# Sample key pages turned by 32x32 blocks on VectorE, and their scores as 32-row, 16-column products

### Which function is being tuned?

```python
def sample_sparse_attention(q, k_new, v_new, qi, wi, ki_new, ck, cv, cki, page_table):
    ...
    past = n_pages * PAGE_SIZE
    L = past + T
    top = min(TOPK_MAX, L // 4)
    ...
    _, idx = lax.top_k(sc, top)
    ...
    k_sel = jnp.where(in_past, ck[phys, off].astype(k_new.dtype), k_new[bidx, nidx])
    v_sel = jnp.where(in_past, cv[phys, off].astype(v_new.dtype), v_new[bidx, nidx])
    valid = idx <= qpos[None, :, None]
    return sparse_attend(q, k_sel, v_sel, valid)

def sparse_attend(q, k_sel, v_sel, valid):
    s = jnp.einsum('bthd,btkhd->bthk', q, k_sel).astype(jnp.float32) * (HEAD_DIM ** -0.5)
    s = jnp.where(valid[:, :, None, :], s, -jnp.inf)
    p = jax.nn.softmax(s, axis=-1).astype(v_sel.dtype)
    return jnp.einsum('bthk,btkhd->bthd', p, v_sel)
```

### What does the change do?

A pair of key pages (128 tokens by 1024 words) is turned by one VectorE transpose, which turns each block of 32x32 in its place. Each 32-partition group of the result, `KP`, holds the dimensions of 32 tokens of every page. A batch's scores are 64 products with 32 rows (32 of a head's 64 dimensions) and 16 columns (the queries of a pair of heads, of which one half is zero), each over 512 keys, into PSUM banks 0 to 3, one per token group; the queries are laid out for that in `Qr`. These banks also hold the prompt's scores, so a batch's scores are made whole in one of eight chosen rounds (`S_ROUNDS`), and the next round's prompt scores wait until VectorE has read the banks (Z). The scores against the 64 new keys are a step of their own (G). The ring has three banks in all rounds; ScalarE copies everything out of it but G. Two heads' normalisations share one reciprocal. The rows `hk` and `hq` of the later recurrence are loaded behind the last batch's scores, since `KP` lies in their place.

```diff
...
+        KP = at(HN)(NPG * AW).rearrange("p (g w) -> p g w", g=NPG)
+        assert NPG * AW <= KD * NT
...
-        KTb = [xf(HP * 512).rearrange("p (k t) -> p k t", k=HP) for _ in range(2)]
...
-        NKP, NEARLY = 8, 6
-        kpage = [xk(AW) for _ in range(2)] + [xv(AW) for _ in range(4)] + near[:NKP - NEARLY]
-        vpage = near[NKP - NEARLY:]
+        NPAIR_K = 5
+        kpair = [xk(2 * AW)] + near[:NPAIR_K - 1]
+        vpage = [two[:, AW * e:AW * e + AW] for two in near[NPAIR_K - 1:] for e in range(2)]
         NVP = len(vpage)
-        assert 4 * NKP <= 4 * NPG and NVP >= 8 and NVP % 2 == 0
+        assert NVP >= 8 and NVP % 2 == 0
+        KPB = NPG // 2
+        Qr = xv(BS * HP * 4 * 16).rearrange("p (b k e u x q) -> p b k e u x q", b=BS, k=HP, e=2, u=2, x=2)
...
+        S_ROUNDS = [3, 7, 10, 14, 17, 21, 24, 28]
+
+        def smp_part(b):
+
+            keys = [("K", b, p_) for p_ in range(KPB)] if b < BS else []
+            if b == 0:
+                return keys
+            out = []
+            for c in range(n_pch + 1):
+                out += keys[c:c + 1]
+                out += [("P", b - 1, c)] if c < n_pch else []
+                out += [("V", b - 1, c - 1)] if c else []
+            return out + [("M", b - 1, 0)] + keys[n_pch + 1:] + [("O", b - 1, 0)]
 
         def turns(n):
...
             plan += [("R", 2 * m + 1, 0)] if now else []
             some(2)
+            if with_sample:
+                b = S_ROUNDS.index(m)
+                assert not smp_left and not share_left
+                plan += [("S", b, 0), ("G", b, 0)]
             plan += [("E", 2 * m, 0)] if now else []
-            some(1)
+            if not with_sample:
+                some(1)
             plan += [("E", 2 * m + 1, 0)] if now else []
             plan += turns(2 * m - 1) if before else []
-            some(2)
-            plan += [("N", 2 * m, 0), ("N", 2 * m + 1, 0)] if now else []
+            if not with_sample:
+                some(2)
+            plan += [("N", m, 0)] if now else []
+            if with_sample:
+                plan += [("Z", b, 0), ("X", b, 0), ("X", b, 1)]
+                smp_left, share_left = smp_part(b + 1), shares(b + 1)
             some(3)
-        assert given[1] == len(smp_plan)
-
-
...
-            dve = kind == "S" or (kind == "K" and x % 2) or (kind == "T" and x) or kind == "O"
-            return "dve" if dve else "act"
+            return "dve" if e[0] == "G" else "act"
...
+        RINGS = (4, 5, 6)
+        ring_list = list(ring_no)
+        ring_bank_no = {e: RINGS[r % len(RINGS)] for e, r in ring_no.items()}
...
+        def by_group(a, g):
+
+            return a[:, 0:PAST].rearrange("p (n g i) -> p g n i", n=NPG, g=4)[:, g]
...
+            pair_load(0)
...
+            for n in range(1, BS * KPB):
+                if n >= NPAIR_K:
+                    sp.wait_ge(sem("kpages_turned"), n - NPAIR_K + 1)
+                pair_load(n)
...
+            sp.wait_ge(sem("smp_scores"), 4 * BS)
+            for h in range(HH):
+                sp.dma_start(hk[:, h, :], gates_d[slab["hk"] + h]).then_inc(sem("hg_rows"), 16)
+                sp.dma_start(hq[:, h, :], gates_d[slab["hq"] + h]).then_inc(sem("hg_rows"), 16)
+            sp.wait_ge(sem("ring2_full"), ring_no["G", BS - 1, 0] + 1)
...
+                if m - 1 in S_ROUNDS:
+                    pe.wait_ge(sem("smp_kept"), 4 * S_ROUNDS.index(m - 1) + 4)
...
-                elif kind == "K":
-                    n = b * NPG + x
-                    pe.wait_ge(sem(f"kpage_load{n % NKP}"), 16 * (n // NKP + 1))
-                    o = ring2(e).rearrange("p (k t) -> p k t", k=HP)
+                elif kind == "S":
+                    pe.wait_ge(sem("att_max"), 2 * S_ROUNDS[b] + 2)
+                    for a_ in range(4):
+                        mm(bank(a_).rearrange("p (g i) -> p g i", g=NPG),
+                           sel_b[:, b, :, :, :].rearrange("p k h q -> p (k h q)"), by_group(mb_s, a_),
+                           start=True, stop=False, skip_group_check=True)
+                    pe.wait_ge(sem("kpages_turned"), KPB * (b + 1))
+                    if b == 0:
+                        pe.wait_ge(sem("queries_spread"), 1)
+                    for h in range(2):
+                        for u in range(2):
+                            for a_ in range(4):
+                                rows = slice(32 * a_, 32 * a_ + 32)
+                                for k in range(HP):
+                                    d0 = P * k + HD * h + 32 * u
+                                    last = mm(bank(a_)[32 * k:32 * k + 16].rearrange("p (g i) -> p g i", g=NPG),
+                                              Qr[rows, b, k, h, u, :, :].rearrange("p x q -> p (x q)"),
+                                              KP[rows, :, d0:d0 + 32], start=False, stop=True, skip_group_check=True)
+                                if (h, u) == (1, 1):
+                                    last.then_inc(sem("smp_scores"), 1)
+                elif kind == "G":
+                    o = ring2(e)
+                    mm(o[:, 0:NS], sel_b[:, b, :, :, :].rearrange("p k h q -> p (k h q)"), mb_s[:, PAST:SK],
+                       start=True, stop=False, skip_group_check=True)
                     for k in range(HP):
-                        last = tr(o[:, k, :], kpage[n % NKP][:, P * k:P * k + P], ident)
-                    last.then_inc(sem("ring2_full"), 1)
-                elif kind == "S":
-                    c, w = chunks_s[x]
-                    o = ring2(e)
-                    mm(o[:, 0:w], sel_b[:, b, :, :, :].rearrange("p k h q -> p (k h q)"), mb_s[:, c:c + w],
-                       start=True, stop=False, skip_group_check=True)
-                    if x < 4:
-                        for g in range(4 * x + 2, 4 * x + 4):
-                            pe.wait_ge(*ring_kept(("K", b, g)))
-                    if b == 0 and x == 0:
-                        pe.wait_ge(sem("queries_spread"), 1)
-                    for k in range(HP):
-                        keys = KTb[x % 2][:, k, :] if x < 4 else KT[:, k, SEQ:NT]
-                        last = mm(o[32 * k:32 * k + 32, 0:w], Qz[:, k, b, :, :].rearrange("p h q -> p (h q)"), keys,
-                                  start=False, stop=True, skip_group_check=True)
+                        last = mm(o[32 * k:32 * k + 32, 0:NS], Qz[:, k, b, :, :].rearrange("p h q -> p (h q)"),
+                                  KT[:, k, SEQ:NT], start=False, stop=True, skip_group_check=True)
                     last.then_inc(sem("ring2_full"), 1)
                 elif kind == "P":
...
+            run(V.memset(Qr, 0.0), ch)
+            for h in range(2):
+                for u in range(2):
+                    r0 = 64 * h + 32 * u
+                    src = qT[r0:r0 + 32, :, SEQ:NT].rearrange("p k (b q) -> p b k q", b=BS)
+                    for a_ in range(4):
...
-                    nk, q = P * (att_steps[b][0] + 1), b % 4
-                    dve.wait_ge(sem("att_exp"), b + 1)
-                    run(V.reciprocal(rinv[:, q:q + 1], rsum[:, q:q + 1]), ch)
-                    p_ = Pp[b % NPP][:, 0:nk]
-                    run(V.tensor_scalar(p_, p_, rinv[:, q:q + 1], None, ALU.mult), sem("att_normed"))
+                    nk, q = P * (att_pairs[b][0] + 1), 2 * b % 4
+                    dve.wait_ge(sem("att_exp"), 2 * b + 2)
+                    run(V.reciprocal(rinv[:, q:q + 2], rsum[:, q:q + 2]), ch)
+                    for h in range(2):
+                        p_ = Pp[(2 * b + h) % NPP][:, 0:nk]
+                        run(V.tensor_scalar(p_, p_, rinv[:, q + h:q + h + 1], None, ALU.mult), sem("att_normed"))
+                elif kind == "K":
+                    n = KPB * b + x
+                    dve.wait_ge(sem(f"kpage_load{n % NPAIR_K}"), 32 * (n // NPAIR_K + 1))
+                    if b >= 1 and x == 0:
+                        dve.wait_ge(sem("smp_scores"), 4 * b)
+                    run(V.transpose(KP[:, 2 * x:2 * x + 2, :].rearrange("p g w -> p (g w)"), kpair[n % NPAIR_K]),
+                        sem("kpages_turned"))
+                elif kind == "Z":
+                    for a_ in range(4):
+                        dve.wait_ge(sem("smp_scores"), 4 * b + a_ + 1)
+                        run(V.tensor_scalar(by_group(Psm, a_), bank(a_).rearrange("p (g i) -> p g i", g=NPG), -1.0,
+                                            HUGE, ALU.mult, ALU.min, accum_out=smx[:, a_:a_ + 1]), sem("smp_kept"))
+                    ring_copy(dve, run, V.tensor_copy, ("G", b, 0))
                 elif (kind, x) == ("X", 0):
                     run(V.tensor_reduce(snm, smx[:, 0:5], AX.X, ALU.min), sem("smp_max"))
                 elif kind == "M":
...
```

More of the change, by code:

```diff
@@ L231, in hybrid_layer @@
         smx, srs, (snm, sri) = xf(8), xf(2), [xf(1) for _ in range(2)]
-        n_near = (Z - Y - 3 * SEQ - 2 * SEQ - 2 * HP * 512 - PTC * 512 - SK - P - 28) // AW
-        near = [xf(AW) for _ in range(n_near)]
```

(117 more changed lines are left out.)

### Where does the old version spend its time?

One profiled execution on the slowest core, in us unless ns is written; L12 is line 12 of the kernel. 1 busy time (PEld: TensorE's weight loads), 2 busy tenths in 40 slices (PEclk: granted clock), 3 DMA queues, 4 the chain that ended last, 5 costly groups with the idle time before them and its releaser, 6 DMA issues.

```text
span 1500.1 us, 28877 instructions
## 1 busy us (share of the span) xinstructions
PE 1444.8 (96%) x10644; PEld 1306.9 (87%) x10644; DVE 925.6 (62%) x1670; ACT 494.0 (33%) x916; POOL 524.9 (35%) x548
## 2 busy tenths in 40 slices
PE   8999999999999999999999999988989999998999
PEld 8988999999999999999867666667888998887897
DVE  5348632799999999700176666657984566138222
ACT  5336533122233111112256666662016312333010
POOL 6422252345533223626022222221553354225030
PEclk9999999999999999999999999999989999999999
DMA  7021242132333323121287788864025543223111
GB/s 233 1 85 46 64 132 80 45 102 73 102 118 131 102 73 130 57 71 60 73 299 251 262 289 280 288 215 165 2 86 168 177 149 104 83 79 102 46 36 43
DMA packets 116942, 183.67 MB, mean 122 GB/s; under 512 B 24961, under 2 KB 75202, under 8 KB 116802
## 3 DMA queue, kind: packets, MB, share of 16 engines
q1 hardware_dynamic: 100930, 146.16, 29.2%
q0 software_dynamic: 11264, 34.61, 6.9%
q10 hardware_dynamic: 4608, 1.05, 0.3%
HBM read 147.95 MB, written 33.83 MB: 121 GB/s over the span
## 4 chain that ended last, share of the span: by engine, by line
PE 84%; DVE 7%; ACT 3%; issue 3%; POOL 2%; DMA 0%; ACTq 0%; SPq 0%; DVEq 0%; POOLq 0%
PE PS L1161 32%; PE PS L1238 7%; PE PS L1589 4%; PE PS L1588 4%; PE PS L1587 4%; PE PS L1202 4%; PE PS L1168 3%; PE PS L1381 2%; PE PS L1343 2%; PE PS L1395 2%; PE PS L1373 2%; PE PS L1417 2%; PE PS L1364 2%; PE PS L1443 2%; ACT buf L1873 1%
## 5 line engine op out<-in xcount | busy, mean ns | idle before, releaser
L1161 PE MATMUL PS<-hn_hi,w_two 128*128 128x384 f32 (+1 forms) x1632 | 396.1, 326 | 0.0
L1161 PEld LDWEIGHTS PS<-hn_hi,w_two 128*128 128x128 f32 x1632 | 287.7, 188 | 0.0
L1161 PE MATMUL PS<-hn_lo,w_two 128*128 128x384 f32 (+1 forms) x816 | 266.2, 326 | 0.0
L2104 DVE TENSOR_SCALAR_CACHE_REDUCE buf<-buf,buf 128x384 f32<-128x384 f32 (+6 forms) x224 | 243.4, 1152 | 1.1
L983 POOL TENSOR_TENSOR w_two<-buf,w_two 128x512 fp32r<-128x512 f32 (+1 forms) x153 | 222.3, 1453 | 12.1
L977 POOL CAST w_two<-buf 128x2048 fp32r<-128x2048 f32 (+2 forms) x43 | 75.9, 1766 | 412.0 <-DMA buf<-in_w_in_dram 141.6
L744 POOL DMA_DIRECT2D buf<-in_cache_v_dram x128 | 72.7, 568 | 234.9 <-PE PS L1417 127.4
L1161 PEld LDWEIGHTS PS<-hn_lo,w_two 128*128 128x128 f32 x816 | 153.2, 188 | 0.0
L2161 DVE CUSTOM_DVE_ANT_0 buf<-PS,buf 128x1024 f32<-128x1024 f32 (+7 forms) x64 | 48.5, 758 | 144.6 <-PE PS L1343 109.4
L1873 ACT ACTIVATE buf<-PS 128x512 f32<-128x512 f32 (+4 forms) x200 | 101.6, 508 | 100.1 <-PE PS L1373 65.8
L1587 PE MATMUL PS<-w_two,mix_hi 128*128 128x256 f32 (+1 forms) x352 | 119.9, 341 | 7.1 <-POOL w_two L983 5.2
(11 more groups left out here) (308 smaller groups left out, 2810.1 us busy)
## 6 DMA issues: line engine op xcount, KB each, us to landing
buf<-in_cache_k_dram SPq DMA_DIRECT2D x128, 256.0 KB, 4.7
buf<-in_cache_v_dram POOLq DMA_DIRECT2D x128, 256.0 KB, 4.9
buf<-in_w_in_dram SPq DMA_DIRECT2D x26, 1024.0 KB, 6.0
gates_scratch<-buf SPq DMA_DIRECT2D x40, 544.0 KB, 3.0
buf<-gates_scratch SPq DMA_DIRECT2D x40, 544.0 KB, 4.8
buf<-in_x_prompt_dram SPq DMA_DIRECT2D x16, 512.0 KB, 4.6
out_dram<-buf SPq DMA_DIRECT2D x20, 256.0 KB, 2.2
out_dram<-buf SPq DMA_DIRECT2D x2, 2048.0 KB, 8.0
```

The costliest lines, as they stand in the source:

```text
L1161: last = mm(ps[0:min(w, P), 512 * j:512 * j + tn], wt[:, k, P * half:min(w, P * half + P)], xt_[:, k, t0:t0 + tn], start=m == 0, stop=m == ...
L2104: run(V.tensor_scalar(marks[j][0:r], v, t, None, op, ALU.add, accum_out=CN[0:r, j:j + 1]), ch, wait=j == NJ - 1)
```

### How fast was the old version?

| what | us |
|---|---|
| median of 3 runs | 1500.03 (1499.89 to 1501.37) |
| span of the profiled execution | 1500.1 |
| TensorE matmuls busy in the span | 1444.8 |
| VectorE busy | 925.6 |
| ScalarE busy | 494.0 |
| GpSimd busy | 524.9 |
| chain that ended last: TensorE's share | 84% |

### What was expected?

TensorE, VectorE and DMA were to meet near 210 us, with coupling the next limit; 45 to 55 us for it made a stage near 260 us, so 1500 - 46 = 1454 us. Predicted 1455 us, 1430 to 1492 in 8 of 10.

### Did it help?

New time over old: 1.0339, so slower.

The changed kernel takes 1552.87 us (median, 1544.72 to 1555.68), the kernel before beside it 1500.7 us (1499.89 to 1502.27): slower by 3.4%, ratio 1.0339 with a 95% interval of 1.0322 to 1.0356. The forecast was 1455 us. The profiled execution has a span of 1550.7 us.

The account below looks back on a forecast made before the run.

Parts of the forecast that it names:

- The allowance for waits: Attention stage: 45 to 55 us for coupling between engines at eight batches, giving a stage near 260 us.
- three engines near 210 us: Attention stage: TensorE about 204 us, VectorE about 208 us and the DMA some 210 us.
- the wait for the banks: At each of eight batches TensorE waits for banks that VectorE empties; part of the 45 to 55 us.
- The saving: TensorE in the attention stage: 68 us of key turns plus 17 us of page scores, 85 us less work.
- the 0.56 us read for a pair of prompt halves: Prompt scores: two 64-row halves at 0.282 us each, 0.56 us a pair, taken to show that row groups overlap.
- The overlap of the small products: Page scores: if all 16 tiles of 32x32 overlap, a batch's 64 products take 2.1 us, eight batches 17 us.
- a forecast of 208: VectorE in the attention stage: 78 us of turns added, 44.2 and an estimated 15 us of copies removed, about 208 us.
- the small products would not overlap: Page scores, strongest rival: 512 products take 273 us against 102 removed, about 1670 us; any slower result had chance 0.13.
- turns would run at half speed: VectorE key turns at half the assumed speed would only eat the gain, near 1500 us; no chance of its own.
- key pages that come late and stop VectorE: Key loads in the attention stage: late pages now stop VectorE; part of the 45 to 55 us.
- The rows of the later recurrence: 4 MB loaded after the last scores instead of between batches; part of the 45 to 55 us.

### Why was the prediction wrong?

**The main cause.** The change took 67.7 us of key turns off TensorE and made the stage 49 us longer (335 against 286 us from the first prompt scores on). TensorE was idle for 79.6 us in place of 15.5, and its granted clock over the stage fell from 0.99 to 0.83. The larger part of both comes from the order of its steps: each batch's scores are now made in one lump, and the steps right behind them on TensorE need what four bank reads, a minimum and an exponential on two other engines make of it. It stood for 29.0 us there (1.1 us in the kernel before) and for 14.5 us ahead of the lumps (0.5 us before). With the order alone changed, so that prompt work stands in those places, the kernel took 1510.8 us in place of 1552.9: 42.1 of the 52.2 us. With the turns on VectorE cut short in both, the same reordering gave 28.7 us, so most of it doesn't hang on when VectorE turns.

**The allowance for waits: the step that failed.** The forecast put three engines near 210 us, added 45 to 55 us for waits between them, and so came to a stage near 260 us, of which TensorE would work for 204. It named the wait for the banks, but had no row for its size, didn't follow the plan to the step behind the exponential, and held no term for the clock. In the same window (from 722 us to the end of the stage) the kernel took 354 us: TensorE was idle for 80.8 us, and by the estimate below some 40 us of its work were the half clock's. That is about 120 us where 45 to 55 were allowed, and it turned the sign: with the allowance right, the smaller saving below would still have left a stage near 290 us, shorter than the 306 before.

**The clock was left out.** In one batch the clock went from 1.00 to 0.50 (1.2 GHz) in a wait of 3.94 us and TensorE then worked at 0.50 for another 4 us. By the trace the clock stood at 0.50 for 111 of the stage's 335 us (the mean of 0.83 says as much), and TensorE was busy in 86 of them; in the kernel before it was 3 us. At the full clock those 86 us would be up to 43 us shorter, an estimate that lets work take twice as long at half the clock. The products with the values, unchanged by the diff, went from 278 to 337 ns each and from 38.5 to 51.0 us. With 44.4 us of useless transposes put into the waits they were back at 279 ns and 38.8 us, and the kernel was 12.6 us faster than without them. The Trainium skill, "TensorE: Matmul & The Clock Gate", section "HAM oscillation — how this bites in real kernels", describes waits that let the clock fall, so that the next burst starts at the low one; there the waits are for the DMA, here the trace shows it for waits on VectorE and ScalarE, such as the one of 3.94 us.

**The saving.** The forecast took 85 us off TensorE: 68 of key turns and 17 of page scores, which were to fall from 34.1 to 17 us, as four products of 512 columns in 0.53 us. The rows count two instructions for each such product (256 for 8 batches x 4 chunks x 4 pairs of heads), so four take 1.07 us, and 64 products on 16 tiles take as long as 16 on 4; the 0.56 us read for a pair of prompt halves has the same slip. Measured were 40.2 us, and 35.3 us in the run with the better order: the scores saved nothing. Nor could all of the turns' 67.7 us come off. In the kernel before, the rows of TensorE's groups add up to 305.4 us where it is busy for 270.5, because neighbours overlap; in its trace the turns have TensorE to themselves for 54.0 us. So TensorE could save some 54 us, not 85. The overlap of the small products was judged rightly: in one batch 128 instructions of about 595 ns took 4.41 us, 128 x 0.595 / 4.41 = 17 at a time. The Trainium skill, "TensorEngine Tiling (Array Packing)", section "Available Configurations", lists 16 tiles of 32x32, and the 17 at a time are close to that.

**VectorE.** A turn was sized at 1.22 us and took 1.245, 79.7 us against 78; the stage's busy time came to 202 us against a forecast of 208. The Trainium skill, "Vector Engine (DVE) Microarchitecture Reference", section 3.8, says that the 32x32 transpose is pipelined to one element per cycle and lane; the trace agrees in so far as a turn of 1024 elements took 1245 ns and a pass over as many, in the kernel before, 1224 ns. With nearly all turns cut to 32 of their 1024 columns, the kernel took 1532.1 us, 21 us less, but only 7.3 us less once the order was mended: most of their cost lay in making the same waits longer.

**The other ways named.** That the small products would not overlap, which would have given 1670 us, and that turns would run at half speed did not happen. The forecast also named key pages that come late and stop VectorE. That was real at the start of the stage, where TensorE worked 12.2 of the first 30 us even with the better order, against 27.3 before. With the key pages loaded ahead of the values and of a store, on top of the better order, VectorE's wait for pages there fell from 7.2 to 0.9 us, TensorE worked 18.6 of those 30 us, and the kernel took 1503.8 us in place of 1510.8. The rows of the later recurrence, which it named too and which are loaded later than before, did not show: the first step behind the attention waited 0.6 us, for ScalarE, as in the kernel before.

**Where the gain went, and what stays open.** With order and loads mended the kernel stands at 1.0025 times the kernel before, not ahead of it, though the 67.7 us of turns are off TensorE. In the 285 us from the first prompt scores on (the last products end 2 us later), TensorE is busy for 231.9 us, at a mean clock of 0.92, and idle for 53 us; before, it was busy for 270.5 of 286 us and idle for 15.5. So 38.6 us less work stand against 37.6 us more waiting. The rows spread the idle time over waits of 2 to 10 us in total, the largest, 10.4 us, for the PSUM banks that the sample's scores borrow from the prompt's. That a place for the scores apart from the prompt's banks would free the gain is argued from these rows only; it was not tried. What is left of the loss at the start of the stage is open too.

### What carries over to other kernels?

On an engine that executes in order, work that is moved away is worth what is left to fill its place, and no more than the time in which it had the engine to itself. Here the key turns were also what TensorE did while other engines worked on its results; before such a change, follow the plan step by step and ask what the engine does in each gap that the removed work used to cover. Count a gap of TensorE by the wait and by the slower work behind it, and first try to move independent work into it: reordering alone gave 42 us here, useless filler 13.

### What did the runs show of the hardware?

Adding 44.4 us of useless transposes made the changed kernel 12.6 us faster, with the granted clock of the stage at 0.91 in place of 0.83. Products of 32 rows and 16 columns keep about 17 instructions in flight, and the two instructions for each fp32 product must be counted when one row is used to price another. During the key loads in the first 30 us of the stage, with the better order, the DMA engines were busy 0.96 of the time at 330 GB/s, and which transfer came first there was worth 7 us.
